# Entry of the cross-attention layers: order of low parts, norm sums, row spreads and memory load

## The diff under test

- The low parts h_lo of chunks 0 to 3 still follow one addition later; those of chunks 4 to 7 all follow the last addition, in both layers.
- The sums of squares stand ahead of chunk 6 of the query tiles (before: chunk 4), and the three spreads of the roots behind the whole query (before: ahead of chunks 6 and 7).
- In the even layer, the memory rows are loaded ahead of the weights of ("outb", 2), with the same waits (before: behind the loads of convolution rows and gates).
- In the even layer, for outb 0 and 1, VectorE makes each gate one addition sooner, and for outb 0 the low parts of the next y one addition sooner; ScalarE makes the two high parts of that y next to each other, ahead of the weights.

```diff
--- before.py
+++ after.py
@@ -356,6 +356,11 @@
         dve.wait_ge(self.hi, KD * (n // 2) + k + 1)
         c.nc.vector.scalar_tensor_tensor(c.Hl[:, k, :], c.X[:, k, :], c.prm[:, k, row:row + 1], c.Hh[:, k, :].bitcast(F32),
                                          ALU.mult, ALU.subtract).then_inc(self.lo, 1)
+
+    def lows_behind(self, dve, n, k, row):
+
+        for m in range(k - 1, k) if 0 < k <= KD // 2 else range(KD // 2, KD) if k == KD - 1 else ():
+            self.low(dve, n, m, row)
 
     def add_square(self, pool, n, k):
         c = self.c
@@ -809,6 +814,11 @@
                 G.load(sp, u, u, r["pool_w"][0, j // 2].rearrange("(k p) n -> p k n", p=P))
                 u += 1
             elif kind in ("outa", "outb") and tile[2] == 0:
+                if tile == ("outb", 2, 0):
+                    sp.wait_ge(rows_stored, 80 * KD)
+                    sp.wait_ge(hist_turned, KD)
+                    wait_result(sp, ("outb", 0, KD - 1))
+                    memory.load(sp)
                 for q, src in enumerate(out_units(w_out, (WB if kind == "outb" else 0) + 256 * j)):
                     G.load(sp, u, u, src)
                     u += 1
@@ -822,11 +832,6 @@
                 load_conv(2 * j + 2)
                 load_conv(2 * j + 3)
                 load_gates(j + 1)
-            if tile == ("outb", 2, 0):
-                sp.wait_ge(rows_stored, 80 * KD)
-                sp.wait_ge(hist_turned, KD)
-                wait_result(sp, ("outb", 0, KD - 1))
-                memory.load(sp)
 
     def gpsimd(pool):
         for u in range(SPLIT):
@@ -1104,9 +1109,8 @@
             swish(2 * g + 3)
             if g == 0:
                 y_high(5, 0)
-                highs_of(4, 5)
                 y_high(5, 1)
-                highs_of(4, 7)
+                highs_of(4, 5, 7)
             else:
                 highs_of(5, 5, 7)
         y_high(6, 0)
@@ -1405,20 +1409,20 @@
             adds(4 + g, 1)
             normalise(i)
             adds(4 + g, 2)
+            gate(i)
             centre(i + 1)
             adds(4 + g, 3)
             normalise(i + 1)
             adds(4 + g, 4)
-            gate(i)
+            gate(i + 1)
             adds(4 + g, 5)
-            gate(i + 1)
-            adds(4 + g, 6)
             if g == 0:
                 y_low(5, 0)
+                adds(4, 6)
+                y_low(5, 1)
                 adds(4, 7)
-                y_low(5, 1)
             else:
-                adds(5, 7)
+                adds(5, 6, 7)
         y_low(6, 0)
         y_low(6, 1)
         for j in (6, 7):
@@ -1438,9 +1442,7 @@
         adds(6, 6, 7)
         for k in range(KD):
             adds(7, k)
-            if k:
-                norm.low(dve, 0, k - 1, ROW_X)
-        norm.low(dve, 0, KD - 1, ROW_X)
+            norm.lows_behind(dve, 0, k, ROW_X)
 
     c.outputs.append((rows_stored, 80 * KD))
     return Stage(sync, gpsimd, tensor, scalar, vector), UNITS, len(order) // 2
@@ -1731,13 +1733,8 @@
 
         def border(k):
 
-            if k == 4:
+            if k == 6:
                 norm.sums(pe, n)
-            if k == 6:
-                norm.spread_out(pe, n, 0)
-                norm.spread_out(pe, n, 1)
-            if k == 7:
-                norm.spread_out(pe, n, 2)
 
         def project_two(h):
 
@@ -1762,6 +1759,8 @@
                 pe.wait_ge(G.freed[0], f0)
                 pe.wait_ge(G.freed[1], f0)
                 G.first_tiles(pe, lambda k: norm.wait_low(pe, n, k), u0, border)
+                for q in range(3):
+                    norm.spread_out(pe, n, q)
                 memory.wait_ready(pe, layer)
                 wait_read(pe, h, "q0", first)
                 memory_tile(h, first, "k")
@@ -2754,13 +2753,12 @@
                 dve.wait_ge(G.half, 2 * (u_out + 4 * g) + k + 1)
                 tt(parts(c.X[:, k, :]), group(c, k % 2)[:, :, 0:PART], parts(c.X[:, k, :]), ALU.add).then_inc(G.freed[k % 2], 1)
                 dve.wait_ge(G.freed[k % 2], f0 + 4 * g + k // 2 + 1)
-                if g == PAIRS - 1 and k:
-                    norm.low(dve, n + 1, k - 1, next_row)
+                if g == PAIRS - 1:
+                    norm.lows_behind(dve, n + 1, k, next_row)
                 if k == 1 and g + 1 < PAIRS:
                     y_rest(g + 1)
                 if k == 4 and g in (3, 4):
                     memory.low(dve, 1, g - 3)
-        norm.low(dve, n + 1, KD - 1, next_row)
 
     c.odd = Stage(gpsimd=border_gpsimd, scalar=border_scalar, vector=border_vector)
     c.short_stored = (rows_stored, 32 * CHUNKS)
```

## What the kernel has to compute

```python
def rmsnorm(x, g):
    return x * lax.rsqrt(jnp.mean(x * x, axis=-1, keepdims=True) + EPS) * g

def cross_attend(h, k, v, w_q, w_o):
    q = jnp.einsum('btd,de->bte', h, w_q).reshape(Bn, T, N_XHEADS, XHEAD_DIM)
    s = jnp.einsum('bthd,bmhd->bhtm', q, k) * (XHEAD_DIM ** -0.5)
    o = jnp.einsum('bhtm,bmhd->bthd', jax.nn.softmax(s, axis=-1), v).reshape(Bn, T, N_XHEADS * XHEAD_DIM)
    return jnp.einsum('bte,ed->btd', o, w_o)

for l in range(DEPTH):                      # DEPTH = 2
    h = rmsnorm(x, norm_mix[l])
    y = even_mixer(h, ...) if l % 2 == 0 else odd_mixer(h, ...)
    x = x + y
    x = x + cross_attend(rmsnorm(x, norm_x[l]), mem_k[l], mem_v[l], w_q[l], w_o[l])
```

## Where the time went without the edit

| what | value |
|---|---|
| time, median of 3 | 2461.55 us (2460.55 to 2465.54) |
| profiled execution, its own time | 2462.75 us |
| span of the profiled execution | 2460.9 us |
| granted TensorE clock, mean | 0.982 |
| PE busy | 2354.4 us (96%) |
| DVE busy | 1547.0 us (63%) |
| POOL busy | 1063.1 us (43%) |
| ACT busy | 729.7 us (30%) |
| last addition into x in the odd layer, L2755 DVE, 128x1092 | 64 times, mean 1294 ns |
| reading of the query, L1973 DVE, 128x1092 | 16 times, mean 1294 ns |

### One profiled run, no edit

One profiled execution on the slowest core, in us unless ns is written; L12 is line 12 of the kernel. 1 busy time (PEld: TensorE's weight loads), 2 busy tenths in 40 slices (PEclk: granted clock), 3 DMA queues, 4 the chain that ended last, 5 costly groups with the idle time before them and its releaser, 6 DMA issues.

```text
span 2460.9 us, 40363 instructions
## 1 busy us (share of the span) xinstructions
PE 2354.4 (96%) x15756; PEld 2275.0 (92%) x15756; DVE 1547.0 (63%) x1846; ACT 729.7 (30%) x1328; POOL 1063.1 (43%) x703
## 2 busy tenths in 40 slices
PE   6999999999989999998799999999999999999997
PEld 5999999989989898888799999999999999899897
DVE  5788989999877223228767677676766556323323
ACT  4232332322325402224322222222222223401224
POOL 4333322212214353446455665656663224254453
PEclk8999999999999999999899999999999999999998
DMA  3122222213331322541122212212223221331442
GB/s 114 56 72 79 69 80 72 81 47 115 134 129 35 121 81 91 165 165 31 39 63 62 70 56 61 59 58 70 61 68 141 80 80 39 125 112 61 127 128 77
DMA packets 233167, 207.50 MB, mean 84 GB/s; under 512 B 11546, under 2 KB 219938, under 8 KB 232530
## 3 DMA queue, kind: packets, MB, share of 16 engines
q1 hardware_dynamic: 220752, 185.00, 24.0%
q10 hardware_dynamic: 12290, 20.74, 2.4%
HBM read 171.79 MB, written 33.91 MB: 84 GB/s over the span
## 4 chain that ended last, share of the span: by engine, by line
PE 51%; DVE 11%; issue 8%; POOL 4%; DMA 2%; ACT 1%; DVEq 0%; SPq 0%; POOLq 0%; ACTq 0%
PE PS L286 22%; PE PS L2252 18%; PE PS L1720 2%; PE PS L1635 2%; PE PS L1681 2%; POOL w_hi L223 2%; POOL w_lo L198 2%; DVE odd_U L2692 1%; DVE odd_CV L2685 1%; PE PS L1660 1%; DMA a_KV<-in_cache_mem_k 1%; DMA w_raw<-in_w_v 1%; DVE odd_CV L2682 1%; POOL norm_ACC L365 1%; PE PS L1672 1%
## 5 line engine op out<-in xcount | busy, mean ns | idle before, releaser
L198 POOL TENSOR_TENSOR w_lo<-w_raw,w_hi 128x512 fp32r<-128x512 f32 x276 | 420.4, 1528 | 811.4 <-ACT w_hi L192 804.2
L286 PE MATMUL PS<-h_hi,w_hi 128*128 128x364 f32 x1344 | 302.1, 333 | 15.4 <-issue 7.0
L286 PE MATMUL PS<-h_hi,w_lo 128*128 128x364 f32 x1344 | 300.3, 332 | 0.0
L286 PE MATMUL PS<-h_lo,w_hi 128*128 128x364 f32 x1344 | 299.6, 331 | 0.0
L205 POOL TENSOR_TENSOR w_lo<-odd_B,w_hi 128x512 fp32r<-128x512 f32 x128 | 189.4, 1480 | 163.5 <-ACT w_hi L2360 163.5
L286 PEld LDWEIGHTS PS<-h_hi,w_hi 128*128 128x128 f32 x1344 | 235.2, 191 | 17.9 <-issue 10.3
L286 PEld LDWEIGHTS PS<-h_hi,w_lo 128*128 128x128 f32 x1344 | 236.7, 191 | 0.0
L286 PEld LDWEIGHTS PS<-h_lo,w_hi 128*128 128x128 f32 x1344 | 235.9, 190 | 0.0
L223 POOL TENSOR_TENSOR w_hi<-w_raw,ones 128x512 fp32r<-128x512 f32 x92 | 118.4, 1287 | 235.2 <-PE PS L286 156.5
L192 ACT ACTIVATE w_hi<-w_raw 128x512 fp32r<-128x512 f32 x184 | 112.0, 626 | 323.8 <-PE PS L286 240.3
L286 PE MATMUL PS<-y_hi,w_hi 128*128 128x364 f32 x768 | 171.4, 331 | 7.1 <-DVE x_res L1279 3.9
(11 more groups left out here) (336 smaller groups left out, 5431.6 us busy)
## 6 DMA issues: line engine op xcount, KB each, us to landing
odd_B<-in_w_in_odd SPq DMA_DIRECT2D x96, 256.0 KB, 3.1
w_raw<-in_w_in_even SPq DMA_DIRECT2D x80, 256.0 KB, 3.1
a_KV<-in_cache_mem_k SPq DMA_DIRECT2D x64, 256.0 KB, 4.8
a_KV<-in_cache_mem_v SPq DMA_DIRECT2D x64, 256.0 KB, 3.3
y_scratch<-odd_CV SPq DMA_DIRECT2D x16, 544.0 KB, 2.9
odd_YR<-y_scratch SPq DMA_DIRECT2D x8, 1088.0 KB, 5.4
w_raw<-in_w_out_even SPq DMA_DIRECT2D x32, 256.0 KB, 2.8
w_raw<-in_w_q SPq DMA_DIRECT2D x32, 256.0 KB, 2.9
```

Of the source, the lines that this page charges most:

```text
L198: c.nc.gpsimd.tensor_tensor(c.Wl[:, slot % SPLIT, :], c.Wraw[:, slot % RAW, :], c.Wh[:, slot % SPLIT, :].bitcast(F32), ALU.subtract).then_ ...
L286: mm = pe.matmul(ps[:, q, 0:PART], w, a[:, q * PART:(q + 1) * PART], start=first and n == 0, stop=last and n == 2)
```

## A guess before measuring

TensorE was taken to bound the kernel, so idle time taken from it counts, less what is added: 4.5 (outb 1) + 2.5 (outb 2) + 2 x 2.5 (entries) = 12 us faster, 2449.5 us, range 2443 to 2457.

## On the chip

New time over old: 0.9942, so faster.

The kernel after the change takes 2446.1 us (median of 4, 2445.22 to 2450.93) against 2461.83 us: a ratio of 0.9942 with a 95% interval of 0.993 to 0.9954. The medians differ by 15.7 us; by the ratio the gain is 14.3 us (11.3 to 17.2). The profiled execution's span went from 2460.9 to 2444.7 us, by 16.2 us. In the page after, busy time of PE fell by 8.0 us though it runs the same instructions: they met less of the low clock (the mean granted clock is 0.986 against 0.982).

The account below looks back on a forecast made before the run.

Parts of the forecast that it names:

- Most of the 3.27 us ahead of outb 1 goes, about 2.5, and 2 of the clock: Ahead of outb 1: sooner gates and low parts save about 2.5 us of TensorE's y_lo wait, plus 2 us of slow matmuls.
- Ahead of outb 2 only 2.5 of the 6.59 us come back, since y_lo ends later: Ahead of outb 2: memory rows come early, but y_lo (ending 734.27) and VectorE-bound additions limit the gain to 2.5 of 6.59 us.
- At the entries 2.1 us and 2 from the clock, less 4.4 of which 2.0 were paid before: Entries, per layer: shorter wait 2.1 us, clock about 2; spreads behind the query cost 4.4, 2.0 paid before; net say 2.5.
- way to the other side: Late swish delays outb additions; idle behind query drops key tile's clock in both layers; gains eaten, 2464 us; slower 0.05.

## Looking back

### Why the prediction was right, and where its sizes were off

The main cause of the gain is the order of VectorE's and ScalarE's work in the even layer's outb. With VectorE's gates and low parts one addition sooner there, ScalarE's two high parts next to each other, and nothing else changed, the kernel took 2452.31 us against 2458.66 (ratio 0.9977, 0.9966 to 0.9987), the largest gain of any part. In the three traces with this order TensorE has the products ahead of the even layer's query done 780.64 to 781.04 us after the start, in the four with the old order and the old load of the memory rows after 789.09 to 789.84: 8.1 to 9.2 us sooner. In the trace of the whole change against that of the kernel before it is 8.70 of 16.2 us; the rest there comes from the two cross-attention entries, 4.33 and 1.08 us, and from stretches that the change doesn't touch, 2.1 us. By the times this part is worth less, 5.7 us (3.2 to 8.4) of 14.3; why the traces show more of it is not known.

**"Most of the 3.27 us ahead of outb 1 goes, about 2.5, and 2 of the clock": right, too small.** The wait went whole (3.31 us by the starts), and with it the slow stretch behind it: the granted clock was 0.50 (1.2 GHz) from 703 to 709 us before, after a wait of 3.27 us, and 1.00 (2.4 GHz) from 700 to 706 us after, with no wait. The seven groups of three matmuls between 702.86 and 709.25 us took 6.4 us instead of 7 x 0.50 = 3.5, so the slow clock cost 2.9 us in this trace, and 6.2 us came instead of 4.5. The same wait of 3.27 us stands in four more traces, in which outb 1 was left as before, and there the slow stretch cost 2.8, 1.5, 1.5 and 1.4 us. In the one with low parts, sums and spreads moved it was over after three groups:

```profile
705.71 1.05 PE L286 MATMUL PS<-y_hi,w_lo 128*128 128x364 f32 x3
706.60 0.66 PE L286 MATMUL PS<-y_hi,w_hi 128*128 128x364 f32 x3
```

So the 2 us for the clock are about the mean of the five (2.0). What was mis-sized is the wait: 3.3 us went, and the prediction gives no reason why 0.8 of them should stay.

**"Ahead of outb 2 only 2.5 of the 6.59 us come back, since y_lo ends later": right in size, half wrong in what does it.** 8.70 - 6.2 = 2.5 us came in this pair of traces. Loading the memory rows sooner and nothing else left TensorE waiting 3.62 us for y_lo, so the named wait did hide a second one. The first product of outb 2 came 9.90 us sooner, 3.7 more than outb 1 had gained, and 1.2 of these were lost again up to the query. The prediction laid this to VectorE's additions; the wait for one there was 0.19 us, and 0.8 us went into slow matmuls behind the 3.62 us. And the prediction gave the gain to the sooner load. With the load left where it was and only the gates sooner, outb 2 started at 728.26 us, against 728.11 in the whole change. The load stood in the queue behind the load of a convolution row that waits for a gate, so a sooner gate issued it at 718.71 instead of 728.07 us. Both parts take away the same wait, and in the traces they don't add: without the sooner load the even layer's query started at 782.08 us, with it at 782.48. The times lean the other way (ratio 0.9962 without it, 0.9942 with it), within overlapping intervals, so that stays open.

**"At the entries 2.1 us and 2 from the clock, less 4.4 of which 2.0 were paid before": right up to the key tile; that the whole came out is luck.** The waits fell to 1.44 and 1.50 us, and the clock stayed up behind them. From the end of the products ahead of the query to the key tile's start TensorE's lead over the kernel before grew from 8.70 to 10.73 us in the even and from 13.94 to 16.43 us in the odd layer: by 2.03 and 2.49, of the 2.5 predicted for each. Behind the spreads TensorE then waits 1.97 us in both layers for the rows and the reading of the query. In the odd layer the key tile fell to the low clock behind that (0.63 instead of 0.40 us for two matmuls), and of 16.43 us of lead 15.02 were left at the first scores: 1.4 us lost. In the even layer the clock stayed up, and 2.30 us more were gained, because the kernel before had waited 1.83 us there for ScalarE's copy of the key tile, a_KN, and run slow behind it. The wait in the kernel before (us in total, times, longest), and the stretch behind it, with a granted clock of 0.50 (the number ahead of the last two):

```profile
PE PS L1649 <- ACT a_KN L1852: 1.8, 1, 1.8
```

```profile
832.00:835.00 3.00, 3.00 (x16) 3.00 (x15) 1.38 (x2) 2.08 (x3) 0.00 (x0) 0.50 0.79 240
```

Neither is usual. In the other three kernels with the later spreads the key tile fell to the low clock in both layers, and took 11.81 to 11.94 us from its start to the first scores; in the other three kernels with the spreads in their old place the even layer took 10.35 to 10.50 us for this, and not the 12.84 of the kernel before. So 4.33 + 1.08 = 5.4 us, against the 5.0 predicted, hold for this pair of executions. With low parts, sums and spreads moved and nothing else, the kernel gained 2.2 us (ratio 0.9991, 0.9981 to 1.0). What the prediction's sum left out is the low clock in the key tile, 1.4 us per layer, which it had only in its way to the other side.

**What the prediction did not see: the two moves at the entry need each other.** It priced them as a gain and a cost side by side. With the low parts alone moved the kernel took 2463.4 us (ratio 1.0018): the query starts sooner, but GpSimd's additions of squares don't end sooner, and at the sums TensorE waits 3.83 and 3.89 us and then runs slow. With the sums and spreads alone moved it took 2467.1 us (1.0028). Together: 2456.71 us (0.9991, 0.9981 to 1.0). The later sums are the price of the short entry.

**The predicted way to the other side** (a late swish that holds VectorE, a low clock behind the query in both layers) came true by small parts only: with the gates sooner VectorE waits 0.16 to 0.17 us for each swish, and no addition held TensorE up in outb 0 and 1, where the gates were moved. The clock fell in one of the two key tiles of this trace, and in both wherever else low parts, sums and spreads were moved together; at 1.4 us each that is less than the gains.

What is left: 12 us were forecast, and 15.7 measured by the medians (14.3 by the ratio). In the traces 1.7 us are outb, 8.7 against 4.5 + 2.5. Another 2.1 us lie where the program was not changed, 0.91 between the entries and 1.18 behind the last. Such stretches differ by as much without any change of theirs: from the odd layer's first scores to the end it took 340.51 us before and 339.33 after, and 338.29 to 339.37 in the six other traces; from the even layer's first scores to the end of the last product ahead of the odd query it took 1239.23 and 1238.32 us, and 1238.31 to 1241.93 in the six. So these 2.1 us are not claimed for the change. The single parts' measured ratios (0.9977 for the gates, 0.9991 for low parts and sums together, 0.9989 for the load) multiply to 0.9957, against 0.9942 (0.993 to 0.9954) for the whole; each of them is uncertain by about 0.001, so the difference shows nothing. The whole change without the gates was not run, nor were the gates of outb 0 apart from those of outb 1.

### What to carry to other kernels

A wait that the profile names can hide the next one: before pricing its removal, look up when the instruction's other inputs are ready (here y_lo, ready 2.1 us before the memory rows' 736.4 us), and what the named load itself stood behind in its queue. On an engine that is busy throughout, price a wait with the slow matmuls after it: the wait of 3.27 us cost 4.7 to 6.2 us in five traces. Where a part shortens one wait, follow the slowest chain that runs beside it (here GpSimd's squares): it may turn up as the next wait, and the part then needs its partner to pay at all. And before a sum is called confirmed by one trace before and one after, look at the same stretch in every other trace in which the program is the same there: here that took 4.33 us at the even entry for what it was, a gain that other pairs of traces show as small as 0.8.

### What the runs showed of the hardware that was not expected

A low part of h is an operation of VectorE with two inputs in SBUF, and its duration went with what GpSimd did beside it. Four of them in a row took 8.49 us in the kernel after: the first two 2.62 us together, the last two, beside GpSimd's w_lo and additions of squares, 5.96 us. With GpSimd idle, one took 1.35 us, as in the timeline of DVE of the kernel with low parts and sums moved:

```profile
791.10 1.35 DVE L357 SCALAR_TENSOR_TENSOR h_lo<-x_res,prm,h_hi 128x1092 fp32r<-128x1092 f32 x1
```

The additions suffered as well: four took 10.55 us in the kernel before, where all low parts of h had ended by then, and 12.55 us in the kernel after, where the last two low parts lie beside the first of them. The timelines of POOL, before and then after:

```profile
796.72 10.55 POOL L365 TENSOR_TENSOR norm_ACC<-norm_ACC,norm_SQ 128x1092 f32<-128x1092 f32 x4
```

```profile
786.02 12.55 POOL L370 TENSOR_TENSOR norm_ACC<-norm_ACC,norm_SQ 128x1092 f32<-128x1092 f32 x4
```

So a short entry does not bring the sums: with the low parts alone moved, the four additions began at 794.07 us instead of 796.72, took 12.46 us, and ended at 806.53, against 807.27 before. VectorE's addition into x, which has one input in PSUM, kept its 1.3 us. The Trainium skill, "SBUF — State Buffer", section "Who interferes with whom", says that a VectorE instruction with two SBUF inputs contends with a GpSimd instruction that reads SBUF and one with at most one SBUF input, outside the two-port modes, does not; these durations agree.

The same wait can be followed by either clock, and for a different time. Behind the 1.97 us ahead of the key tile the matmuls ran at full pace in the even layer of the whole change; in its odd layer, and in both layers of the three other kernels with the later spreads, they fell to 0.63 us for two, with only the sums and spreads moved from the first on. Waits of 3.27 us and more were followed by the low clock in each of these rows of the kernel before; those of 1.44 and 1.50 us were not in the kernel after. Behind one and the same wait of 3.27 us the low clock cost 1.4 to 2.9 us in five traces.
